# Expert stages with the second group's first gate-up half fetched during routing, and a reordered last group

## What was changed

As soon as the router's logits are computed, SyncE issues the first gate-up halves of group 1 (four experts) into memory that is free at that time: two experts into xT and rowsf, one into the arena, and one in four pieces into the levels table, the spatial weights and the arena. TensorE reads them there for group 1. The ring places of the first halves are then loaded with group 2's, as soon as group 0's are read. Groups 0 and 1 are written out ahead of TensorE's loop, and the loads of groups 1 and 2 ahead of SyncE's loop. In the last group, the third combination is moved behind the second gate-up half, and the second one goes to other PSUM banks (0 and 1), so it needs no addition ahead of it. The filler products read another part of the constants, and the two gate columns lie elsewhere in the arena.

```diff
--- before.py
+++ after.py
@@ -165,7 +165,7 @@
     return at, n
 
 ARENA = 12288
-WARM = CONST_AT["levels"][0]
+LEVELS_AT = CONST_AT["levels"][0]
 
 
 class Semaphores:
@@ -532,7 +532,15 @@
         ysb = arena[:, 6704:7728]
         weightsT = arena[:, 7728:7728 + T2]
         weights_, weights1 = take(8000, [3, P]), take(8400, [3, P])
-        wgt = {i: arena[:, 10800 + 4 * i:10803 + 4 * i] for i in range(2)}
+        wgt = {i: arena[:, 8864 + 4 * i:8867 + 4 * i] for i in range(2)}
+        ahead = [xT[:, :, :].rearrange("p k t -> p (k t)")[:, 0:PART], rowsf[:, 1024:1024 + PART], arena[:, 8896:8896 + PART]]
+        ahead_pieces = [const[:, LEVELS_AT:LEVELS_AT + 512], const[:, LEVELS_AT + 512:LEVELS_AT + 1024],
+                        sgw[:, :, :].rearrange("p g t -> p (g t)"), arena[:, 8896 + PART:8896 + PART + 512]]
+        AHEAD_LOADS = [7, 7 + 4 + 7]
+
+        def ahead_row(j, k):
+            return ahead[j][:, 512 * k:512 * k + 512] if j < GROUP - 1 else ahead_pieces[k]
+
 
 
         rope_rows_ = take(0, [2, T2])
@@ -750,7 +758,7 @@
                 pe.wait_ge(S.attT_ready, OUT0 + STEPS.index((t, pair)) + 1)
                 if pair == 0:
                     if t == 0:
-                        pe.wait_ge(S_mla[4], 16 * MLA_LOADS[4])
+                        pe.wait_ge(S_mla[4], 16 * (AHEAD_LOADS[0] + MLA_LOADS[4]))
                         pe.wait_ge(S.mla_roped, NH2 // 2)
                     else:
                         pe.wait_ge(S.h2_half, H2_HALF[3] + n + 1)
@@ -1055,9 +1063,30 @@
                     gate_up(slice(j, j + 1), j, 1)
                 for j in pair:
                     down(slice(j, j + 1), j)
+            sp.wait_ge(M[i].pe_step, 1)
+            for j in range(GROUP - 1):
+                sp.dma_start(ahead[j], A["expert_parts"][i][GROUP + j, 0]).then_inc(S_mla[4], 16)
+            for k in range(HALF):
+                sp.dma_start(ahead_pieces[k], A["expert_parts"][i][2 * GROUP - 1, 0, :, 512 * k:512 * k + 512]).then_inc(S_mla[4], 16)
+
+            def four(g, n):
+                for j in range(GROUP):
+                    e = GROUP * g + j
+                    if n == 2:
+                        down(slice(e, e + 1), j)
+                    else:
+                        gate_up(slice(e, e + 1), j, n)
+
+            sp.wait_ge(gu_used[i][0], GROUP)
+            four(2, 0)
+            for g in (1, 2):
+                sp.wait_ge(gu_used[i][1], g * GROUP)
+                four(g, 1)
+                sp.wait_ge(M[i].dn_used, g * 2 * GROUP)
+                four(g, 2)
             sp.wait_ge(M[i].routed, 1)
             groups = sp.value_load(ng[0:1, 0:1], min_val=NE // GROUP, max_val=MAX_GROUPS)
-            with sp.Fori(1, groups) as g:
+            with sp.Fori(3, groups) as g:
                 es = [sp.value_load(eid[0:1, bass.ds(g * GROUP + j, 1)], min_val=0, max_val=NE - 1) for j in range(GROUP)]
                 for half in range(2):
                     sp.wait_ge(gu_used[i][half], g * GROUP)
@@ -1453,11 +1482,12 @@
                 settle()
                 v_.tensor_tensor(weights_, weights_, weights1, ALU.add).then_inc(M[i].weights_ready, 1)
 
-            def add_outputs(g):
-                for t in range(3):
+            def add_outputs(g, tiles=(0, 1, 2), banks=(6, 6, 6)):
+                for t in tiles:
                     w = META if t == 2 else P
                     dve.wait_ge(M[i].combined, 3 * g + t + 1)
-                    v_.tensor_tensor(tile2(h[0:w, t, :]), tile2(h[0:w, t, :]), PS[0:w, 6:8, :], ALU.add).then_inc(M[i].added, 1)
+                    v_.tensor_tensor(tile2(h[0:w, t, :]), tile2(h[0:w, t, :]), PS[0:w, banks[t]:banks[t] + 2, :],
+                                     ALU.add).then_inc(M[i].added, 1)
             def gathered(n, only=None):
 
                 for half in range(2) if only is None else (only,):
@@ -1508,12 +1538,14 @@
                 weights()
                 settle()
                 if is_last:
-                    add_outputs(g)
+                    add_outputs(g, (0, 1), (6, 0))
                 else:
                     selection()
                 dve.wait_ge(M[i].silu, g + 1)
                 v_.tensor_tensor(hid2, sl, PS[:, 2, DE:2 * DE], ALU.mult).then_inc(M[i].hidden, 1)
-                if not is_last:
+                if is_last:
+                    add_outputs(g, (2,))
+                else:
                     add_outputs(g)
                     gathered(g + 1)
             with dve.Fori(0, final) as g:
@@ -1580,7 +1612,7 @@
             def warm(n):
 
                 for _ in range(n):
-                    mm(PS[:, 5, :], lhsT=ident, rhs=const[:, WARM:WARM + 512], start=True, stop=True)
+                    mm(PS[:, 5, :], lhsT=ident, rhs=const[:, 0:512], start=True, stop=True)
             warm(9)
             pe.wait_ge(M[i].vec_step, 3)
             mm(PS[:, 6, 192:256], lhsT=cst("ones"), rhs=sums[:, 4, :], start=True, stop=True)
@@ -1609,11 +1641,11 @@
             groups = pe.value_load(ng[0:1, 0:1], min_val=NE // GROUP, max_val=MAX_GROUPS)
             final = pe.value_load(ng_last[0:1, 0:1], min_val=NE // GROUP - 1, max_val=MAX_GROUPS - 1)
 
-            def combine(n, t, bank=6):
+            def combine(n, t, bank=6, adds=None):
 
                 w = META if t == 2 else P
                 if bank == 6:
-                    pe.wait_ge(M[i].added, 3 * n + t + 1)
+                    pe.wait_ge(M[i].added, 3 * n + (t if adds is None else adds) + 1)
                 for c in range(2):
                     if t == 0:
                         pe.wait_ge(M[i].y_copied, 2 * n + c + 1)
@@ -1633,20 +1665,27 @@
                     last = nc.tensor.transpose(PS[:, 4, P * t:P * t + w], weights_[0:w, t, :], ident[0:w, 0:w])
                 last.then_inc(M[i].hid_turned, 1)
 
-            def group(g, is_last):
+            def group(g, is_last, is_first=False, is_ahead=False):
 
                 for half in range(2):
                     pe.wait_ge(M[i].xgT_ready, 2 * g + half + 1)
-                    pe.wait_ge(gu_loaded[i][half], g * 64 + 64)
+                    if is_ahead and half == 0:
+                        pe.wait_ge(S_mla[4], 16 * AHEAD_LOADS[i])
+                    else:
+                        pe.wait_ge(gu_loaded[i][half], g * 64 + (64 if half or is_first else 0))
                     for k in range(HALF * half, HALF * half + HALF):
                         for j in range(GROUP):
                             last = mm(PS[BLK * j:BLK * (j + 1), 2, :], lhsT=xgT[:, k, j * BLK:(j + 1) * BLK],
-                                      rhs=gu[j][:, k, :], start=k == 0, stop=k == KD - 1)
+                                      rhs=ahead_row(j, k) if is_ahead and half == 0 else gu[j][:, k, :],
+                                      start=k == 0, stop=k == KD - 1)
                             if k % HALF == HALF - 1:
                                 last.then_inc(gu_used[i][half], 1)
                     if is_last and half == 0:
-                        for t in range(3):
-                            combine(g, t)
+                        combine(g, 0)
+                        pe.wait_ge(M[i].xgT_ready, 2 * g + 2)
+                        combine(g, 1, 0)
+                if is_last:
+                    combine(g, 2, 6, 1)
                 if not is_last:
                     combine(g, 0)
                     select(g + 2, 0)
@@ -1664,7 +1703,9 @@
                                       rhs=w[:, f, n * 512:(n + 1) * 512], start=f == 0, stop=f == 1)
                             if f == 1:
                                 last.then_inc(M[i].dn_used, 1)
-            with pe.Fori(0, final) as g:
+            group(0, False, is_first=True)
+            group(1, False, is_ahead=True)
+            with pe.Fori(2, final) as g:
                 group(g, False)
             group(final, True)
             for t, bank in ((0, 6), (1, 0), (2, 2))[0:3 - i]:
```

## What the kernel has to compute

```python
def hier_moe(hn, w_grp, w_exp, w_gate, w_up, w_down):
    ...
    g_logits = (xf @ w_grp).astype(jnp.float32)
    grp = jnp.argmax(g_logits, axis=-1).astype(jnp.int32)
    ...
    top_p, top_i = lax.top_k(jax.nn.softmax(e_in, axis=-1), TOP_K_IN_GROUP)
    gate = p_g * top_p / jnp.sum(top_p, axis=-1, keepdims=True)
    expert = grp[:, None] * EXPERTS_PER_GROUP + top_i.astype(jnp.int32)
    ...
    def expert_block(args):
        xb, e = args
        hh = jax.nn.silu(xb @ w_gate[e]) * (xb @ w_up[e])
        return hh @ w_down[e]
    ys = lax.map(expert_block, (xs, blk_expert)).reshape(p_slots, d)
    y = jnp.zeros((n + 1, d), ys.dtype).at[slot_tok].add(ys * slot_w[:, None])[:n]
```

## The kernel as it stood

| what | value |
|---|---|
| median of 3 runs | 2573.46 us |
| the profiled execution: its time, its span | 2575.96 us, 2574.1 us |
| PE, DVE, ACT busy over the span | 94%, 27%, 13% |
| L1643 gate-up products, 2048 in all | 264.6 us busy, 73.1 us idle before them, behind expert_parts |
| L1663 down products, 1024 in all | 119.8 us busy, 24.4 us idle before them, behind ACT |
| L1620 combining products | 198.5 us busy, 5.3 us idle before them |
| loads of expert_parts | 384 of 1024.0 KB |
| DMA rings of expert_parts on the chain that ended last | 23% of the span |

### Its profile

One profiled execution on the slowest core, in us unless ns is written; L12 is line 12 of the kernel. 1 busy time (PEld: TensorE's weight loads), 2 busy tenths in 40 slices (PEclk: granted clock), 3 DMA queues, 4 the chain that ended last, 5 costly groups with the idle time before them and its releaser, 6 DMA issues.

```text
span 2574.1 us, 29603 instructions
## 1 busy us (share of the span) xinstructions
PE 2415.0 (94%) x11424; PEld 1465.5 (57%) x11424; DVE 694.7 (27%) x1575; ACT 342.2 (13%) x829; POOL 48.4 (2%) x95
## 2 busy tenths in 40 slices
PE   8999999999999999999999988889889998988887
PEld 6777647775677755777576544444337553444432
DVE  1112631112211262111222432323333343232333
ACT  1101230002100133000210200000013220000001
POOL 2000000000100000000000000000000000000000
PEclk9999999999999999999999999999999999999999
DMA  9443424433644243443283399999993259999997
GB/s 318 147 147 115 147 78 168 147 118 115 235 157 160 91 148 109 138 159 132 87 295 125 131 399 422 422 422 422 422 399 106 82 237 406 422 422 422 422 422 304
DMA packets 205207, 618.88 MB, mean 240 GB/s; under 512 B 15005, under 2 KB 120294, under 8 KB 155734
## 3 DMA queue, kind: packets, MB, share of 16 engines
q1 hardware_dynamic: 198080, 610.25, 61.1%
q0 software_dynamic: 1600, 5.06, 0.6%
q10 hardware_dynamic: 5462, 2.67, 0.4%
HBM read 616.89 MB, written 1.05 MB: 240 GB/s over the span
## 4 chain that ended last, share of the span: by engine, by line
PE 67%; DMA 24%; DVE 3%; SPq 2%; issue 1%; ACT 1%; DVEq 1%; POOL 0%; POOLq 0%; ACTq 0%
DMA ring<-expert_parts 23%; PE PS L2366 23%; PE PS L2376 12%; PE PS L1643 6%; PE PS L1550 4%; PE PS L2418 2%; PE PS L2464 2%; PE PS L2615 2%; PE PS L1600 2%; PE PS L1620 2%; SPq L1042 2%; PE PS L758 1%; PE PS L1156 1%; PE PS L2447 1%; PE PS L1663 1%
## 5 line engine op out<-in xcount | busy, mean ns | idle before, releaser
L2366 PE MATMUL PS<-xT,ring 128*128 128x256 f32 x2816 | 626.9, 381 | 6.2 <-DMA ring<-ffn_gate_up 2.8
L2366 PEld LDWEIGHTS PS<-xT,ring 128*128 128x128 f32 x2816 | 537.3, 191 | 115.4 <-issue 40.9
L1643 PE MATMUL PS<-ring,arena 128*32 128x512 f32 x2048 | 264.6, 661 | 73.1 <-DMA ring<-expert_parts 73.1
L2376 PE MATMUL PS<-ring,arena 128*128 128x512 f32 x704 | 315.9, 592 | 0.0
L1600 PE MATMUL PS<-arena,xn 128*128 128x128 f32 (+1 forms) x1536 | 271.4, 306 | 4.3 <-DVE arena L1359 4.3
L1600 PEld LDWEIGHTS PS<-arena,xn 128*128 128x128 f32 (+1 forms) x1536 | 215.4, 189 | 90.7 <-issue 31.7
L2075 DVE TENSOR_TENSOR arena<-PS,rb 128x256 f32<-128x256 f32 x88 | 37.4, 425 | 728.1 <-PE PS L2366 727.8
L1643 PEld LDWEIGHTS PS<-ring,arena 128*32 128x32 f32 x2048 | 75.8, 120 | 251.6 <-issue 251.4
L2376 PEld LDWEIGHTS PS<-ring,arena 128*128 128x128 f32 x704 | 133.5, 190 | 132.6 <-issue 126.8
L1460 DVE TENSOR_TENSOR h<-h,PS 128x1024 f32<-128x1024 f32 (+1 forms) x96 | 116.8, 1217 | 323.3 <-PE PS L1620 323.3
L1620 PE MATMUL PS<-arena 128*128 128x512 f32 (+1 forms) x404 | 198.5, 615 | 5.3 <-DVE h L1460 5.3
(11 more groups left out here) (383 smaller groups left out, 1715.6 us busy)
## 6 DMA issues: line engine op xcount, KB each, us to landing
ring<-expert_parts SPq DMA_DIRECT2D x384, 1024.0 KB, 14.9
ring<-ffn_gate_up SPq DMA_DIRECT2D x88, 1024.0 KB, 7.7
ring<-ffn_down SPq DMA_DIRECT2D x44, 1024.0 KB, 9.8
ring<-w_in SPq DMA_DIRECT2D x16, 768.0 KB, 5.5
ring<-conv_w_in SPq DMA_DIRECT2D x12, 1024.0 KB, 12.3
ring<-w_out_rows SPq DMA_DIRECT2D x8, 768.0 KB, 6.8
ring<-ple_gate SPq DMA_DIRECT2D x8, 768.0 KB, 5.9
rows<-norm_gains POOLq DMA_DIRECT2D x8, 512.0 KB, 9.1
```

Of the source, the lines that this page charges most:

```text
L1643: last = mm(PS[BLK * j:BLK * (j + 1), 2, :], lhsT=xgT[:, k, j * BLK:(j + 1) * BLK], rhs=gu[j][:, k, :], start=k == 0, stop=k == KD - 1)
L2366: last = mm(PS[:, 4 + local % 4, s * 256:(s + 1) * 256], lhsT=w[:, s, k, j * P:(j + 1) * P], rhs=xT[:, k, META:T2], start=k == 0, stop=k = ...
L2376: return mm(PS[:, 2 * t + n, :], lhsT=hid[:, j, t * P:(t + 1) * P], rhs=w[:, j, n * 512:(n + 1) * 512], start=first, stop=final, skip_grou ...
```

## Timing with the edit

About level: a run takes 0.32% less time than it did.

The changed kernel took 2564.03 us, the median of 14 runs (2558.73 to 2567.91). The kernel before, run beside it, took 2572.18 us, the median of 14 (2567.20 to 2586.19). The ratio is 0.9968, with a 95% interval of 0.9958 to 0.9978. That is 8.2 us, with 5.7 to 10.8 us as the interval. The forecast was 2563 us.

The account below looks back on a forecast made before the run. Each expert stage was taken as bound by the weight stream at 422 GB/s for most of its length. Gains of 2 x 4.0 + 2.9 = 10.9 us take 2573.5 to 2562.6, predicted as 2563 us, range 2555 to 2570.

Parts of the forecast that it names:

- The cause: Each expert stage: still-single buffers make group 2's down weights wait for group 1's down products; 4.0 of 9.9 us survive.
- the terms of the sum within each stage: Per stage: 9.9 us lead minus 5.9 us idle queue leaves 4.0; the stage ends add 2.4 and perhaps 0.5 us.
- when the weights flow again after a wait: Group 2's down weights: loading starts some 3.4 us after group 1's down products end at 1507.7.
- why the second stage's end was tighter: End of second stage: its tail was taken as tighter, so the new order takes perhaps 0.5 us there, against 2.4.
- The idle time in the queues: Before group 2's down weights: queues idle 5.9 us, from about 1505.2 until some 3.4 us after 1507.7.
- The last group: End of each stage: down products start behind combinations and additions; new order takes 2.4 us in first, perhaps 0.5 in second.
- The way to end slower: TensorE's first groups: denser products lower the clock, each down release comes 8 us later, 2 x 3 us lost, 2580 us.
- The sum: Both stages together: 2 x 4.0 + 2.9 = 10.9 us gained, from 2573.5 to 2562.6 us.

Follow-up runs that it names:

- the second profile: The changed kernel run once more with nothing edited: 2563.16 us, ratio 0.9965 to the kernel before.

## Review

### Why the prediction was right

The prediction was 2563 us in a range of 2555 to 2570, and the kernel took 2564.03 us. The cause held, and so did the terms of the sum within each stage. Two of its steps did not: when the weights flow again after a wait, and why the second stage's end was tighter; neither moved the total by more than about a microsecond. That the number itself came within 1.4 us is in part luck: the measured gain is 8.2 us where 10.9 had been forecast, and the kernel before had a median of 2572.18 us beside it and not the 2573.46 us from which the forecast started. By "opening stretch" I mean the time from group 0's down products to the first wait for weights in group 3, and by "last stretch" that from the second-half gate-up products of the last group but one to the last down products.

**What sets the gain.** The change moves 4 MB of weights of each expert stage, 9.9 us of transfer, ahead of the stage, but gives back only 4 us of it. The cause is the down weights. They have one place per expert, so group 2's cannot be loaded until group 1's down products have read that place. The lead of 9.9 us runs into this wait, and the queues stand idle for 5.8 us. After the change they moved 16 and 0 GB/s in the two stretches from 1500 to 1504 us, and SyncE issued the next loads at 1503.90 us, 0.1 us after the end of group 1's down products. The kernel before moves 425 GB/s at that point. The opening stretch went from 66.68 and 67.53 us to 62.89 and 63.10 us, which is 3.8 and 4.4 us; 4.0 had been forecast for each.

**That it is this wait was shown in three ways.** With only 2 MB fetched early, the opening stretch stayed at 63.83 and 63.05 us, and the kernel took 2564.76 us: half of the bytes give nearly the whole gain. With 4.4 us of filler work for TensorE in group 1 of the changed kernel, the stretch grew to 67.21 and 67.44 us, and the ratio to the kernel before rose from 0.9968 to 0.9993. With the same filler and no early fetch the stretch stayed at 67.95 and 67.83 us, where the kernel without filler has 67.49 and 67.28, since there the stream is still busy with group 2's second half when group 1's down products end. The whole time of that kernel does not fit as well: 2576.10 us, about 5 us more than without the filler by the two ratios (1.0009 against 0.9989, with intervals that overlap). The stages hold 1.3 us of it, and the cause of the rest stays open. Waits of this kind stand in SyncE, which issues the loads: the Trainium skill, in "DMA: Bandwidth & Descriptors", section "Anatomy of one DMA — SWDGE (gpsimd) path", states that the DMA engines themselves do not wait on semaphores and only work off their queues. The trace agrees, as the queues move 0 GB/s while SyncE waits (1502 to 1504 us).

**The idle time in the queues.** 5.9 us was forecast, and by the missing bytes it was 5.8 us in the first stage and 5.9 in the second. Where it lies was forecast wrong: the whole start-up of 3.4 us had been put between the release of a buffer and the first byte. The trace shows it divided. Group 1's down products end at 1503.76 us and by its bytes the stream starts at about 1505.5 us, 1.7 us later. TensorE starts on group 3's second half at 1537.30 us, 33.5 us after that release, and the three sets of four loads between them take 29.8 us; so another 2.0 us lie between the last byte and TensorE's start. The sum is untouched, since the stream's end before the idle time comes as much earlier as its start behind it.

**The last group.** Forecast were 2.4 us in the first stage and 0.5 in the second; measured 2.30 and 0.66 us (last stretch 42.17 to 39.87 us, 40.48 to 39.82 us). With the new last group alone it was 39.75 and 39.74 us. Four transfers of 9.94 us are 39.8 us: the stream is the bound of this stretch now, and TensorE waits 2.50 us for the down weights. With the old last group and the early fetch kept, it was 40.47 and 42.18 us. So the old order was bound by TensorE and did not belong to one stage with its 2.4 us: I had taken the second stage as tighter, and in this other profile the first one is.

**The way to end slower.** It was that the clock falls in the first groups as the products become denser, that each release of the down weights' places comes 8 us later, and that the lead is gone. The clock does fall there, in both kernels: the first stage takes about 29.2 us up to group 0's down products in all eight profiles and the second takes 24.5 to 33.7. But no row shows density as the cause: in the changed kernel's first stage the granted clock is 1.00 through the gate-up products and 0.50 from 1458 to 1466 us, behind a wait of 1.93 us for VectorE. Nor does it take the lead: in the execution with 32.29 us the opening stretch behind it is 63.03 us. It is a cost that comes and goes with the execution. Group 1 takes 25.71 us with and without the change, so the products written out did not slow it.

**The sum.** 8.0 us for the early fetch and 2.9 us for the last groups made 10.9 us. The traces give 11.3 us for the two stages together (437.15 + 435.98 against 430.80 + 431.02), and 11.0 us by the second profile. The measured ratios are 0.9968 and 0.9965, or 8.2 and 9.0 us, with intervals that reach to 10.8 and 12.1 us. With the early fetch alone 7.7 us were measured, with the last group alone 2.8 us. Whether some 2 us of cost sit outside the two stages stays open: one stretch where they could be, the start of the second stage, scatters by 9 us between executions. It took 24.51 to 33.65 us in the five profiles with the early fetch and 24.52 to 29.18 us in the three without.

### What to carry to other kernels

A prefetch gives at most what the next place in the order of loads allows. Before sizing one, follow the stream past the prefetched piece to the first buffer that it must wait for, and ask when that comes free: here 2 MB of 4 MB did the work, and the way to more should be a second place for the down weights or an earlier end of group 1, not more bytes (neither was tried; the opposite was, and a later end of group 1 by 4.3 us cost 4.3 us). Where a stream is the bound in the steady state, the places to gain are its two ends; check at the end of the stage whether the last products wait for their weights, and move everything else out of their way until they do. Here this took 2.3 and 0.7 us off the two stages.

### What the runs showed of the hardware

One and the same program, the changed kernel, was granted two different clocks at the same place. The stretches of the first profile and then of the second, in the start of the second stage:

```profile
2095.00:2100.00 5.00, 3.62 (x22) 2.90 (x22) 2.71 (x7) 0.00 (x0) 0.00 (x0) 1.00 1.02 429
2100.00:2105.00 5.00, 5.00 (x25) 3.26 (x23) 1.22 (x1) 0.00 (x0) 0.00 (x0) 1.00 1.00 418
```

```profile
2095.00:2100.00 5.00, 4.11 (x18) 3.21 (x18) 2.30 (x5) 0.00 (x0) 0.00 (x0) 0.77 1.02 428
2100.00:2105.00 5.00, 5.00 (x11) 2.87 (x11) 0.00 (x0) 0.00 (x0) 0.00 (x0) 0.50 1.01 421
```

And the timelines of the same two, selection products after a wait for VectorE:

```profile
2096.38 4.29 PE L1632 MATMUL PS<-arena,xn 128*128 128x128 f32 x24 [1.97 <-DVE arena L1388]
```

```profile
2095.89 6.19 PE L1632 MATMUL PS<-arena,xn 128*128 128x128 f32 x24 [2.00 <-DVE arena L1388]
```

TensorE did the same before in both, with an idle time of 1.97 and of 2.00 us. In the first it stayed at 1.00 of its clock (2.4 GHz), in the second it fell to 0.50 (1.2 GHz), and group 0's down products came 32.29 instead of 24.51 us after the first gate-up products. The 7.8 us are as much as the change brings. The Trainium skill, in "TensorE: Matmul & The Clock Gate", section "What's actually happening", says that the window in which the activity is judged is free-running and does not start with the kernel; these two executions agree with that.

The clock also explains the two values of the old last stretch, 42.17 and 40.48 us. The second-half products that begin it took 5.34 us in the first stage of the kernel before and 3.64 us in its second, 1.7 us apart, as the two stretches are. The granted clock over them was 0.68 and 1.00:

```profile
1873.32:1878.66 5.34, 5.34 (x33) 1.63 (x33) 0.00 (x0) 0.00 (x0) 0.00 (x0) 0.68 1.01 420
2516.00:2520.00 4.00, 3.99 (x33) 1.41 (x34) 0.64 (x3) 0.15 (x1) 0.00 (x0) 1.00 1.01 422
```

With the old last group and the early fetch it was the other way about: 3.64 us of products with a stretch of 40.47 us in the first stage, 5.34 us with 42.18 us in the second. In the new order the stretch is 39.7 to 40.0 us in all twelve stages that were profiled with it, though these products took from 3.64 to 6.50 us there. This stretch, bound by the stream, does not feel the clock.
